# Expert stage of a hierarchical MoE step: both gate and up products first, then both down products

## The chip, the cores and the metric

One core of a Trainium2 chip runs the whole program. Its compute engines are TensorE (matmuls and transposes, called PE in the profile), VectorE (DVE), ScalarE (ACT) and GpSimd (POOL); SyncE (SP) issues most transfers, which run on the core's 16 DMA engines. Each engine works through its own queue in order, and the queues meet at semaphores. The metric is the device time of one execution in microseconds.

## The reference, cut to what matters

The reference is one layer of a hybrid decoder trunk: attention and a gated DeltaNet side by side, a merge, and then a mixture of experts over 1024 prompt rows and 8 sample rows of width 1024. Each row goes to 2 of 32 experts. The assignments are sorted by expert into blocks, and every block runs the SwiGLU of its expert, all in float32:

```python
D_MODEL, N_EXPERTS, D_EXPERT, TOP_K_IN_GROUP = 1024, 32, 512, 2

def block_ffn(args):
    xblk, e = args
    return (jax.nn.silu(xblk @ w_gate[e]) * (xblk @ w_up[e])) @ w_down[e]
...
yb = lax.map(block_ffn, (xb, blk_e)).reshape(P, D)
y = jax.ops.segment_sum(yb.astype(jnp.float32) * row_w[:, None], row_tok, num_segments=N + 1)[:N]
```

Each of w_gate, w_up and w_down is 2 MB for one expert.

## The kernel before, in words

The program runs its stages one after another; `stage_experts` is the last but one, between the routing and the combination of the rows. Routing leaves a list of blocks in pairs: a heavy block of up to 128 rows (p = 0) and a light block of up to 64 rows (p = 1), each with its expert. In the profiled execution there are 16 pairs. Every engine runs its own loop over the pairs, and all order comes from semaphores, written out by hand.

**Weights.** A ring in SBUF has six slots of 2 MB: gate, up and down of the heavy block, and the same for the light one. `load_expert` fills one slot with one transfer on SP's queue. The gate and up slots of the first heavy block are loaded during the routing stage. In the loop SP waits for the last matmul that read a slot, and then loads the next pair's expert into it, in the order heavy gate, up, down, light gate, up, down.

**Rows.** GpSimd gathers the rows of a block from DRAM into `x` by an indirect transfer, one pair ahead: as soon as the block's rows have been turned (`turn_x`, `x_turned`), the next gather for the same p goes out.

**TensorE's order for one pair.** Heavy: eight gate matmuls into bank `g_ps`, eight up matmuls into bank `u_ps`. Then four transposes of the light block's rows (`turn_x(1, 0)`), four transposes of the hidden tile (`turn_hid`), four more x transposes (`turn_x(1, 1)`), and eight down matmuls into `y_ps`. Light: gate and up step by step side by side, the gate in columns 0 to 63 of the array into partitions 0 to 63 of `g_ps`, the up in columns 64 to 127 into partitions 64 to 127 of `u_ps`. Then x transposes of the next heavy block, hidden transposes, x transposes, and the light down matmuls, again in two column halves. A float32 matmul appears in the profile as two records, so a burst of eight has 16.

**The other engines.** ScalarE takes Silu of the gate bank into `gated`, VectorE multiplies it with the up bank into `hid` and then copies the turned x (`copy_x`, times the norm's gain) and the turned hidden tile (`hidT`) out of PSUM. ScalarE copies the result banks into `y` and stores them on its own queue.

Of the kernel before, what the change touches and what calls it, by code (L numbers as in the profile page):

```python
# [18 lines left out]
F32 = mybir.dt.float32  # L19
# [3 lines left out]
ALU = mybir.AluOpType  # L23
ACT = mybir.ActivationFunctionType
# [2462 lines left out]
def stage_experts(nc, m):  # L2487

    HEAVY_ROWS, LIGHT_ROWS = P, LIGHT
    rows_of = (HEAVY_ROWS, LIGHT_ROWS)  # L2490
    with ExitStack() as ctx:
        def sb(name, shape, dt=F32):
# [6 lines left out]
        gated = sb("gated", [P, 512])  # L2499
        hid = sb("hid", [P, 512])  # L2500
# [4 lines left out]
        g_ps, u_ps = (ctx.enter_context(nc.psum_tensor("ex_ps_" + n, [P, 512], F32))[:] for n in "gu")  # L2505
        h_ps = ctx.enter_context(nc.psum_tensor("ex_h_turned", [P, 4, P], F32))[:]
        y_ps = ctx.enter_context(nc.psum_tensor("ex_y_ps", [P, 2, 512], F32))[:]
        S = semaphores(nc, m, "ex", "gate_done up_done down_done x_turned xT_ready silu_done hid_ready hid_turned "
                       "hidT_ready y_copied column_ready fetch_next all_stored x_padded")
        g_landed, u_landed, d_landed = m.expert_landed  # L2510
        x_landed, y_stored = ([semaphore(nc, m, f"ex_{n}{p}") for p in range(2)] for n in ("x_landed", "y_stored"))
# [10 lines left out]
        with nc.Block() as block:  # L2522
            @block.sync
            def _(sp):
                n = pairs(CE.SP)

                sp.sem_inc(S["gate_done"], 2)
                sp.sem_inc(S["up_done"], 2)
                sp.sem_inc(S["down_done"], 3)

                sp.wait_ge(x_landed[0], 16)
                sp.wait_ge(x_landed[1], 16)
                heavy, light = expert_of(0, 0), expert_of(0, 1)
                load_expert(sp, m, 2, heavy, 0)
                for w in range(3):
                    load_expert(sp, m, w, light, 1)
                with sp.Fori(1, n) as i:
                    for p in range(2):
                        b = i * 2 + p
                        e = expert_of(i, p)  # L2540
                        for w, (sem, need) in enumerate((("gate_done", b + 1), ("up_done", b + 1),
                                                         ("down_done", b * 2 + 1))):
                            sp.wait_ge(S[sem], need)
                            load_expert(sp, m, w, e, p)

            @block.gpsimd
            def _(pool):
# [13 lines left out]
                with pool.Fori(0, n) as i:  # L2561
                    for p in range(2):
                        b = i * 2 + p
                        pool.wait_ge(S["x_turned"], b * 2 + 2)
                        nc.gpsimd.tensor_copy(column[:, p:p + 1], m.row_token[:, bass.ds(i + (MAXH * p + 1), 1)]
                                              ).then_inc(S["column_ready"], 1)
                        pool.wait_ge(S["column_ready"], b + 3)
# [6 lines left out]
            def _(pe):  # L2574
                n = pairs(CE.PE)

                def turn_x(p, half):
                    for c in range(4):
                        k = 4 * half + c
                        mm = nc.tensor.transpose(x_ps[:, k, :], x[:, p, k::KD], m.ident)  # L2580
                    mm.then_inc(S["x_turned"], 1)

                def turn_hid():
                    for k in range(4):
                        mm = nc.tensor.transpose(h_ps[:, k, :], hid[:, k::4], m.ident)
                    mm.then_inc(S["hid_turned"], 1)

                pe.wait_ge(S["x_padded"], 1)
                pe.wait_ge(x_landed[0], 16)
                turn_x(0, 0)  # L2590
                turn_x(0, 1)
                with pe.Fori(0, n) as i:
                    b = i * 2
                    pe.wait_ge(g_landed[0], i * 16 + 16)
                    pe.wait_ge(S["xT_ready"], b * 2 + 2)
                    pe.wait_ge(S["silu_done"], b + 1)
                    for k in range(KD):
                        mm = nc.tensor.matmul(g_ps, xT[:, 0, k, :], wg[0][:, k, :], start=(k == 0), stop=(k == KD - 1))  # L2598
                    mm.then_inc(S["gate_done"], 1)
# [296 lines left out]
```

## Time and profile before

| what | us |
|---|---|
| median of 3 runs | 3027.55 |
| lowest and highest of them | 3022.26, 3027.72 |
| span of the profiled execution | 3020.9 |
| TensorE busy in the span | 2793.7 (92%) |
| VectorE, ScalarE, GpSimd busy | 938.5, 634.1, 470.4 |

The span runs from the first to the last instruction of the one execution that was profiled; the profile gives no other time for that execution, and the time of a run includes what lies around the span. TensorE's mean granted clock in the span is 0.957. A busy TensorE includes the modelled tails of its matmuls, which overlap the next ones.

### The profile page before, as it was taken

The page shows a single profiled execution, that of the slowest core. Times are in us where ns is not written, and L with a number is a line of the kernel's source. Part 1 is how long each engine was busy: PE and PEld are TensorE (multiplying, and loading weights), DVE is VectorE, ACT ScalarE, POOL GpSimd, SP SyncE. Part 2 cuts the span into 40 slices and gives each one's busy share as a digit, 9 for nine tenths or more (in the row PEclk, how much of TensorE's full clock was granted, in tenths as well). Part 3 has the DMA queues.
Part 4 walks back from the last instruction along what each step waited for, and adds up shares of the span by engine and source line. Part 5 has one row for each costly group of instructions (what it writes and reads, how often), then busy time and mean ns, then how long its engine had stood idle before and what let it go on. Part 6 is the DMA issues. An engine that isn't in the chain of part 4 may idle for free. (4 is left out here: it accounts for less than half of the span.)

```text
span 3020.9 us, 32872 instructions
## 1 busy us (share of the span) xinstructions
PE 2793.7 (92%) x12713; PEld 1906.1 (63%) x12713; DVE 938.5 (31%) x1889; ACT 634.1 (21%) x1392; POOL 470.4 (16%) x492
## 2 busy tenths in 40 slices
PE   7999999999899999999999879999997599999993
PEld 4556677677677777777777668888754344444441
DVE  3454343344334334334334242212113311111113
ACT  2122122122223323323223141111000011111110
POOL 3111211211222222222223010000000000000002
PEclk8999999999999999999999689999998799999997
DMA  6113011312011011011011345550220699999995
GB/s 230 35 53 112 29 60 44 97 53 74 22 29 29 1 29 30 1 30 30 1 30 29 115 154 182 199 182 24 86 70 29 257 414 382 384 384 383 382 382 212
DMA packets 162482, 397.76 MB, mean 132 GB/s; under 512 B 11579, under 2 KB 102971, under 8 KB 150019
## 3 DMA queue, kind: packets, MB, share of 16 engines
q1 hardware_dynamic: 147842, 361.14, 32.9%
q0 software_dynamic: 6176, 21.83, 2.0%
q10 hardware_dynamic: 8336, 13.03, 1.2%
q8 instruction: 88, 1.44, 0.2%
q14 instruction: 40, 0.33, 0.0%
HBM read 323.02 MB, written 73.14 MB: 131 GB/s over the span
## 5 line engine op out<-in xcount | busy, mean ns | idle before, releaser
L483 PE MATMUL at_p<-ring,hT 128*128 128x512 f32 x1152 | 539.2, 615 | 1.3 <-PEq L2755 1.2
L1055 PE MATMUL dn_p<-hT,ring 128*128 128x344 f32 x1536 | 483.2, 459 | 14.5 <-DVE dn_nq L1472 12.0
L483 PEld LDWEIGHTS at_p<-ring,hT 128*128 128x128 f32 x1152 | 304.2, 274 | 167.4 <-issue 90.9
L1055 PEld LDWEIGHTS dn_p<-hT,ring 128*128 128x128 f32 x1536 | 281.3, 193 | 136.2 <-DVE dn_nq L1472 13.5
L1955 PE MATMUL mx_prod<-hT,ring 128*128 128x256 f32 (+1 forms) x1024 | 234.9, 383 | 2.9 <-PEq L2755 2.9
L1955 PEld LDWEIGHTS mx_prod<-hT,ring 128*128 128x128 f32 x1024 | 195.6, 191 | 31.6 <-issue 3.1
L2667 DVE TENSOR_TENSOR ex_hid<-ex_ps_u,ex_gated 128x512 f32<-128x512 f32 (+1 forms) x32 | 22.2, 692 | 508.0 <-PE ex_ps_u L2602 273.4
L1649 POOL TENSOR_TENSOR ring<-ring,dn_level 128x512 f32<-128x512 f32 x96 | 127.1, 1341 | 149.1 <-DVE ring L1491 81.2
L1955 PE MATMUL mx_prod<-oBT,ring 128*128 128x256 f32 (+1 forms) x512 | 119.3, 387 | 10.6 <-DMA ring<-in_w_out_b 10.6
L1631 POOL TENSOR_SCALAR ring<-ring,conv_w 128x1024 f32<-128x1024 f32 x24 | 71.9, 2996 | 337.2 <-ACT ring L1279 337.2
L2614 PE MATMUL ex_y_ps<-ring,ex_hidT 128*128 128x512 f32 x256 | 114.1, 598 | 6.6 <-DVE ex_hidT L2670 6.6
L2598 PE MATMUL ex_ps_g<-ring,ex_xT 128*128 128x512 f32 x256 | 116.3, 608 | 0.9 <-DVE ex_xT L2654 0.9
L1955 PEld LDWEIGHTS mx_prod<-oBT,ring 128*128 128x128 f32 x512 | 99.0, 194 | 25.8 <-DMA ring<-in_w_out_b 11.0
L1451 DVE SCALAR_TENSOR_TENSOR ring<-ring,conv_w 128x1024 f32<-128x1024 f32 x72 | 98.5, 1368 | 49.2 <-POOL ring L1631 48.8
L2626 PE MATMUL ex_ps_g<-ring,ex_xT 128*64 128x512 f32 x256 | 113.3, 595 | 0.0
L2626 PE MATMUL ex_ps_u<-ring,ex_xT 128*64 128x512 f32 x256 | 113.3, 595 | 0.0
L848 ACT ACTIVATE oBT<-oBT,at_orow 128x128 f32<-128x128 f32 (+1 forms) x192 | 84.7, 442 | 133.5 <-DVE at_orow L660 133.5
L2602 PE MATMUL ex_ps_u<-ring,ex_xT 128*128 128x512 f32 x256 | 112.5, 592 | 0.0
L587 PEld LDWEIGHTS at_p<-at_kv,oBT 128*128 128x128 f32 x560 | 78.5, 197 | 53.3 <-issue 28.0
L2693 ACT ACTIVATE ex_y<-ex_y_ps 128x512 f32<-128x512 f32 (+1 forms) x64 | 38.1, 595 | 338.8 <-PE ex_y_ps L2614 244.5
L1561 DVE TENSOR_TENSOR dn_Tt<-dn_Tt,dn_x 128x512 f32<-128x512 f32 x96 | 66.1, 688 | 125.9 <-PE dn_x L1180 125.9
L669 DVE COPY oBT<-at_p 128x256 f32<-128x256 f32 (+1 forms) x96 | 52.3, 545 | 168.3 <-PE at_p L571 167.8
(439 smaller groups left out, 3772.3 us busy)
## 6 DMA issues: line engine op xcount, KB each, us to landing
ring<-in_w_e_gate SPq DMA_DIRECT2D x32, 2048.0 KB, 11.7
ring<-in_w_e_up SPq DMA_DIRECT2D x32, 2048.0 KB, 14.8
ring<-in_w_e_down SPq DMA_DIRECT2D x32, 2048.0 KB, 13.8
y_scratch<-tails SPq DMA_DIRECT2D x16, 2048.0 KB, 8.3
ring<-in_w_in SPq DMA_DIRECT2D x13, 2048.0 KB, 14.5
ring<-in_w_in SPq DMA_DIRECT2D x32, 512.0 KB, 7.1
mx_w_a<-in_w_out_a SPq DMA_DIRECT2D x32, 256.0 KB, 2.9
y_scratch<-ex_y ACTq DMA_DIRECT2D x16, 512.0 KB, 8.8
```

The lines of the kernel that those rows point to most:

```text
L483: mm = nc.tensor.matmul(bank, perm_tokens(m.hT, g, t, k), weights[:, k, :], start=(k == 0), stop=(k == KD - 1))
L587: mm = nc.tensor.matmul(po[:, c:c + E], pT[:, hp % 2, h, blk * P:(blk + 1) * P], kv[:, (a - 1 + blk) % 3, 1, c:c + E], start=(blk == blks[ ...
L848: nc.scalar.activation(prob[:, hp % 2, h, first:2 * P], prob[:, hp % 2, h, first:2 * P], ACT.Exp, bias=orow[:, a % 2, HW + c:HW + c + 1], ...
L1055: mm = nc.tensor.matmul(bankp[j][:, 0:C3], weights[:, k, WPOS[part], :], m.hT[:, k, j * C3:(j + 1) * C3], start=(k == 0), stop=(k == KD - 1))
L1451: ins = nc.vector.scalar_tensor_tensor(out=conv[:, 0:SEQ], in0=raw[:, tap:tap + SEQ], scalar=m.conv_w[:, cw, tap:tap + 1], in1=conv[:, 0:SEQ],
L1631: nc.gpsimd.tensor_scalar(conv[:, 0:SEQ], raw[:, 0:SEQ], m.conv_w[:, cw, 0:1], None, ALU.mult).then_inc(S["tap0"], 1)
L1649: nc.gpsimd.tensor_tensor(half(Us, u), half(U_, u), bcast(level[:, 1 + lev, :].unsqueeze(1), [P, 4, P]), ALU.mult).then_inc(S["Us_ready"], 1)
L1955: mm = nc.tensor.matmul(prod[:, 3 * (n % 2) + i, 0:width], w[:, k, cols], src[:, k, start:start + width], start=(k == 0), stop=(k == KD - 1))
L2598: mm = nc.tensor.matmul(g_ps, xT[:, 0, k, :], wg[0][:, k, :], start=(k == 0), stop=(k == KD - 1))
L2602: mm = nc.tensor.matmul(u_ps, xT[:, 0, k, :], wu[0][:, k, :], start=(k == 0), stop=(k == KD - 1))
L2614: mm = nc.tensor.matmul(y_ps[:, half, :], hidT[:, 0, k, :], wd[0][:, k, 512 * half:512 * (half + 1)], start=(k == 0), stop=(k == 3))
L2626: mm = nc.tensor.matmul(bank[side, :], xT[:, 1, k, 0:LIGHT], w[:, k, :], start=(k == 0), stop=(k == KD - 1))
```

## The change

The order on TensorE within one pair becomes: heavy gate, heavy up, light gate and up, hidden transposes of the heavy block, all eight x transposes of the next heavy block, heavy down, hidden transposes of the light block, all eight x transposes of the next light block, light down. Both x blocks of the first pair are turned ahead of the loop. The light gate and up write the two partition halves of one new bank, `l_ps`, so that the heavy banks need not be free. `gated` and `hid` get a half for each block. SP reloads the slots in the new order (heavy gate, up, light gate, up, heavy down, light down), and the light gate and up are the first loads of the stage. The counting semaphores are split by block. VectorE and ScalarE follow: the hidden copy comes ahead of both x copies, and both Silus come ahead of the output copies. The diff, cut to its core:

```diff
--- before.py
+++ after.py
...
-        gated = sb("gated", [P, 512])
-        hid = sb("hid", [P, 512])
+        gated, hid = (sb(n, [P, 2, 512]) for n in ("gated", "hid"))
...
-        g_ps, u_ps = (ctx.enter_context(nc.psum_tensor("ex_ps_" + n, [P, 512], F32))[:] for n in "gu")
+        g_ps, u_ps, l_ps = (ctx.enter_context(nc.psum_tensor("ex_ps_" + n, [P, 512], F32))[:] for n in "gul")
...
-        S = semaphores(nc, m, "ex", "gate_done up_done down_done x_turned xT_ready silu_done hid_ready hid_turned "
-                       "hidT_ready y_copied column_ready fetch_next all_stored x_padded")
+        S = semaphores(nc, m, "ex", "column_ready fetch_next all_stored padded")
         g_landed, u_landed, d_landed = m.expert_landed
-        x_landed, y_stored = ([semaphore(nc, m, f"ex_{n}{p}") for p in range(2)] for n in ("x_landed", "y_stored"))
+        x_landed, y_stored, x_turned, xT_ready, gate_done, up_done, silu_done, hid_ready, hid_turned, hidT_ready, \
+            down_done, y_copied = ([semaphore(nc, m, f"ex_{n}{p}") for p in range(2)] for n in
+                                   ("x_landed", "y_stored", "x_turned", "xT_ready", "gate_done", "up_done", "silu_done",
+                                    "hid_ready", "hid_turned", "hidT_ready", "down_done", "y_copied"))
...
                 sp.wait_ge(x_landed[0], 16)
                 sp.wait_ge(x_landed[1], 16)
                 heavy, light = expert_of(0, 0), expert_of(0, 1)
+                load_expert(sp, m, 0, light, 1)
+                load_expert(sp, m, 1, light, 1)
                 load_expert(sp, m, 2, heavy, 0)
-                for w in range(3):
-                    load_expert(sp, m, w, light, 1)
+                load_expert(sp, m, 2, light, 1)
                 with sp.Fori(1, n) as i:
-                    for p in range(2):
-                        b = i * 2 + p
-                        e = expert_of(i, p)
-                        for w, (sem, need) in enumerate((("gate_done", b + 1), ("up_done", b + 1),
-                                                         ("down_done", b * 2 + 1))):
-                            sp.wait_ge(S[sem], need)
-                            load_expert(sp, m, w, e, p)
+                    heavy, light = expert_of(i, 0), expert_of(i, 1)
+                    sp.wait_ge(gate_done[0], i)
+                    load_expert(sp, m, 0, heavy, 0)
+                    sp.wait_ge(up_done[0], i)
+                    load_expert(sp, m, 1, heavy, 0)
+                    sp.wait_ge(gate_done[1], i)
+                    load_expert(sp, m, 0, light, 1)
+                    sp.wait_ge(up_done[1], i)
+                    load_expert(sp, m, 1, light, 1)
+                    sp.wait_ge(down_done[0], i * 2)
+                    load_expert(sp, m, 2, heavy, 0)
+                    sp.wait_ge(down_done[1], i * 2)
+                    load_expert(sp, m, 2, light, 1)
...
-                        pool.wait_ge(S["x_turned"], b * 2 + 2)
+                        pool.wait_ge(x_turned[p], i * 2 + 2)
...
-                pe.wait_ge(S["x_padded"], 1)
+                        mm = nc.tensor.transpose(h_ps[:, k, :], hid[:, p, k::4], m.ident)
+                    mm.then_inc(hid_turned[p], 1)
+
+                pe.wait_ge(S["padded"], 2)
                 pe.wait_ge(x_landed[0], 16)
-                turn_x(0, 0)
-                turn_x(0, 1)
+                turn_x(0)
+                pe.wait_ge(x_landed[1], 16)
+                pe.wait_ge(xT_ready[0], 2)
+                turn_x(1)
                 with pe.Fori(0, n) as i:
-                    b = i * 2
                     pe.wait_ge(g_landed[0], i * 16 + 16)
-                    pe.wait_ge(S["xT_ready"], b * 2 + 2)
-                    pe.wait_ge(S["silu_done"], b + 1)
+                    pe.wait_ge(xT_ready[0], i * 2 + 2)
+                    pe.wait_ge(hid_ready[0], i + 1)
                     for k in range(KD):
                         mm = nc.tensor.matmul(g_ps, xT[:, 0, k, :], wg[0][:, k, :], start=(k == 0), stop=(k == KD - 1))
-                    mm.then_inc(S["gate_done"], 1)
+                    mm.then_inc(gate_done[0], 1)
                     pe.wait_ge(u_landed[0], i * 16 + 16)
                     for k in range(KD):
                         mm = nc.tensor.matmul(u_ps, xT[:, 0, k, :], wu[0][:, k, :], start=(k == 0), stop=(k == KD - 1))
-                    mm.then_inc(S["up_done"], 1)
-                    pe.wait_ge(x_landed[1], i * 16 + 16)
-                    turn_x(1, 0)
-                    pe.wait_ge(S["hid_ready"], b + 1)
-                    turn_hid()
-                    turn_x(1, 1)
-                    pe.wait_ge(S["hidT_ready"], b + 1)
+                    mm.then_inc(up_done[0], 1)
+
+                    pe.wait_ge(g_landed[1], i * 16 + 16)
+                    pe.wait_ge(u_landed[1], i * 16 + 16)
+                    pe.wait_ge(xT_ready[1], i * 2 + 2)
+                    pe.wait_ge(hid_ready[1], i + 1)
+                    for k in range(KD):
+                        for side, w, sem in ((low, wg[1], gate_done[1]), (high, wu[1], up_done[1])):
+                            mm = nc.tensor.matmul(l_ps[side, :], xT[:, 1, k, 0:LIGHT], w[:, k, :],
+                                                  start=(k == 0), stop=(k == KD - 1))
+                            if k == KD - 1:
+                                mm.then_inc(sem, 1)
+
+                    pe.wait_ge(hid_ready[0], i + 2)
+                    turn_hid(0)
+                    pe.wait_ge(x_landed[0], i * 16 + 32)
+                    turn_x(0)
+                    pe.wait_ge(hidT_ready[0], i + 1)
                     pe.wait_ge(d_landed[0], i * 16 + 16)
-                    pe.wait_ge(S["y_copied"], b * 2 + 1)
+                    pe.wait_ge(y_copied[1], i * 2 + 2)
                     for half in range(2):
                         for k in range(4):
                             mm = nc.tensor.matmul(y_ps[:, half, :], hidT[:, 0, k, :],
                                                   wd[0][:, k, 512 * half:512 * (half + 1)],
                                                   start=(k == 0), stop=(k == 3))
-                        mm.then_inc(S["down_done"], 1)
-
-                    b = i * 2 + 1
-                    pe.wait_ge(g_landed[1], i * 16 + 16)
-                    pe.wait_ge(u_landed[1], i * 16 + 16)
-                    pe.wait_ge(S["xT_ready"], b * 2 + 2)
-                    pe.wait_ge(S["silu_done"], b + 1)
-                    for k in range(KD):
-                        for side, bank, w, sem in ((low, g_ps, wg[1], "gate_done"), (high, u_ps, wu[1], "up_done")):
-                            mm = nc.tensor.matmul(bank[side, :], xT[:, 1, k, 0:LIGHT], w[:, k, :],
-                                                  start=(k == 0), stop=(k == KD - 1))
-                            if k == KD - 1:
-                                mm.then_inc(S[sem], 1)
-                    pe.wait_ge(x_landed[0], i * 16 + 32)
-                    turn_x(0, 0)
-                    pe.wait_ge(S["hid_ready"], b + 1)
-                    turn_hid()
-                    turn_x(0, 1)
-                    pe.wait_ge(S["hidT_ready"], b + 1)
+                        mm.then_inc(down_done[0], 1)
+
+                    pe.wait_ge(hid_ready[1], i + 2)
+                    turn_hid(1)
+                    pe.wait_ge(x_landed[1], i * 16 + 32)
+                    pe.wait_ge(xT_ready[0], i * 2 + 4)
+                    turn_x(1)
+                    pe.wait_ge(hidT_ready[1], i + 1)
                     pe.wait_ge(d_landed[1], i * 16 + 16)
-                    pe.wait_ge(S["y_copied"], b * 2 + 1)
+                    pe.wait_ge(y_copied[0], i * 2 + 2)
                     for k in range(4):
                         for half, side in enumerate((low, high)):
                             mm = nc.tensor.matmul(y_ps[side, half, :], hidT[:, 1, k, 0:LIGHT],
                                                   wd[1][:, k, 512 * half:512 * (half + 1)],
                                                   start=(k == 0), stop=(k == 3))
                             if k == 3:
-                                mm.then_inc(S["down_done"], 1)
+                                mm.then_inc(down_done[1], 1)
...
-                nc.vector.memset(x[high, 1, :], 0.0).then_inc(S["x_padded"], 1)
+                nc.vector.memset(x[high, 1, :], 0.0).then_inc(S["padded"], 1)
+                nc.vector.memset(hid[high, 1, :], 0.0).then_inc(S["padded"], 1)
                 n = pairs(CE.DVE)
+                dve.sem_inc(hid_ready[0], 1)
+                dve.sem_inc(hid_ready[1], 1)
...
-                copy_x(0, 0, 1)
-                copy_x(0, 1, 2)
+                                            ).then_inc(xT_ready[p], 1)
+
+                for p in range(2):
+                    copy_x(p, 0, 1)
+                    copy_x(p, 1, 2)
                 with dve.Fori(0, n) as i:
                     for p in range(2):
-                        b = i * 2 + p
                         r = rows_of[p]
+                        up = u_ps if p == 0 else l_ps[high]
                         side = slice(0, P) if p == 0 else high
-                        dve.wait_ge(S["up_done"], b + 3)
-                        dve.wait_ge(S["silu_done"], b + 2)
-                        nc.vector.tensor_tensor(hid[0:r], u_ps[side], gated[side], ALU.mult).then_inc(S["hid_ready"], 1)
-                        copy_x(1 - p, 0, b * 2 + 3)
-                        dve.wait_ge(S["hid_turned"], b + 1)
-                        nc.vector.tensor_copy(hidT[:, p, :, 0:r], h_ps[:, :, 0:r]).then_inc(S["hidT_ready"], 1)
-                        copy_x(1 - p, 1, b * 2 + 4)
+                        dve.wait_ge(up_done[p], i + 1)
+                        dve.wait_ge(silu_done[p], i + 1)
+                        nc.vector.tensor_tensor(hid[0:r, p], up, gated[side, p], ALU.mult).then_inc(hid_ready[p], 1)
+                        dve.wait_ge(hid_turned[p], i + 1)
+                        nc.vector.tensor_copy(hidT[:, p, :, 0:r], h_ps[:, :, 0:r]).then_inc(hidT_ready[p], 1)
+                        copy_x(p, 0, i * 2 + 3)
+                        copy_x(p, 1, i * 2 + 4)
...
+                    act.wait_ge(gate_done[0], i + 1)
+                    nc.scalar.activation(gated[:, 0], g_ps, ACT.Silu).then_inc(silu_done[0], 1)
+                    act.wait_ge(gate_done[1], i + 1)
+                    nc.scalar.activation(gated[high, 1], l_ps[low], ACT.Silu).then_inc(silu_done[1], 1)
...
-                        act.wait_ge(S["gate_done"], b + 3)
-                        if p == 0:
-                            nc.scalar.activation(gated, g_ps, ACT.Silu).then_inc(S["silu_done"], 1)
-                        else:
-                            nc.scalar.activation(gated[high], g_ps[low], ACT.Silu).then_inc(S["silu_done"], 1)
                         act.wait_ge(y_stored[p], i * 16 + 1)
                         for half in range(2):
                             side = slice(0, P) if p == 0 else (low, high)[half]
-                            act.wait_ge(S["down_done"], b * 2 + half + 4)
+                            act.wait_ge(down_done[p], i * 2 + half + 1)
                             nc.scalar.activation(y[0:r, p, 512 * half:512 * (half + 1)], y_ps[side, half, :], ACT.Copy
-                                                 ).then_inc(S["y_copied"], 1)
-                        act.wait_ge(S["y_copied"], b * 2 + 3)
+                                                 ).then_inc(y_copied[p], 1)
+                        act.wait_ge(y_copied[p], i * 2 + 2 + 2 * p)
```

## Rows read from the trace of the kernel before

**Rows 1.** Windows: length, busy of PE, PEld, DVE, ACT, POOL, then PEclk, DMA share, GB/s

```profile
2380.26:2417.20 36.94, 35.08 (x111) 15.58 (x113) 4.55 (x8) 2.38 (x4) 2.61 (x5) 0.94 0.99 396
...
2863.70:2900.73 37.03, 35.21 (x123) 15.39 (x121) 4.55 (x8) 4.85 (x7) 2.26 (x4) 1.00 0.98 383
...
2391.00:2502.00 111.00, 105.51 (x361) 46.13 (x360) 13.65 (x24) 14.55 (x21) 6.77 (x12) 1.00 1.01 413
2502.00:2937.00 435.00, 413.14 (x1419) 180.68 (x1419) 54.59 (x96) 55.13 (x80) 27.13 (x48) 1.00 0.97 381
```

**Rows 2.** TensorE's waits from 2382 to 2976 us: total, times, longest

```profile
PE ex_h_turned L2585 <- DVE ex_hid L2667: 20.2, 32, 0.8
PE ex_y_ps L2614 <- DVE ex_hidT L2670: 6.6, 16, 0.4
```

**Rows 3.** TensorE's timeline over one pass: start, us, what, idle before

```profile
2863.70 7.13 PE L2598 MATMUL ex_ps_g<-ring,ex_xT 128*128 128x512 f32 x16
2870.67 7.03 PE L2602 MATMUL ex_ps_u<-ring,ex_xT 128*128 128x512 f32 x16
2877.54 0.60 PE L2580 MATMUL ex_x_turned<-ident,ex_x 128*128 128x128 f32 x4
2878.58 0.75 PE L2585 MATMUL ex_h_turned<-ident,ex_hid 128*128 128x128 f32 x4 [0.43 <-DVE ex_hid L2667]
2879.16 0.61 PE L2580 MATMUL ex_x_turned<-ident,ex_x 128*128 128x128 f32 x4
2880.18 7.13 PE L2614 MATMUL ex_y_ps<-ring,ex_hidT 128*128 128x512 f32 x16 [0.41 <-DVE ex_hidT L2670]
2887.24 0.64 PE L2626 MATMUL ex_ps_g<-ring,ex_xT 128*64 128x512 f32 x1
2887.25 0.64 PE L2626 MATMUL ex_ps_u<-ring,ex_xT 128*64 128x512 f32 x1
...
2894.26 0.71 PE L2580 MATMUL ex_x_turned<-ident,ex_x 128*128 128x128 f32 x4
2895.80 0.75 PE L2585 MATMUL ex_h_turned<-ident,ex_hid 128*128 128x128 f32 x4 [0.83 <-DVE ex_hid L2667]
2896.39 0.61 PE L2580 MATMUL ex_x_turned<-ident,ex_x 128*128 128x128 f32 x4
2897.14 3.65 PE L2640 MATMUL ex_y_ps<-ring,ex_hidT 128*64 128x512 f32 x16
2900.73 7.13 PE L2598 MATMUL ex_ps_g<-ring,ex_xT 128*128 128x512 f32 x16
```

**Rows 4.** VectorE's timeline in the same pass, the hidden copies

```profile
2879.36 0.69 DVE L2670 COPY ex_hidT<-ex_h_turned 128x512 f32<-128x512 f32 x1 [0.51 <-PE ex_h_turned L2585]
...
2896.59 0.42 DVE L2670 COPY ex_hidT<-ex_h_turned 128x256 f32<-128x256 f32 x1
```

**Rows 5.** SP's issues in time; then loads issued at 2389.70, 2413.20, us to landing

```profile
2380.09 0.35 SPq L2251 DMA_DIRECT2D ring<-in_w_e_down  x1
...
2389.70 0.34 SPq L2251 DMA_DIRECT2D ring<-in_w_e_gate  x1
...
2413.20 0.33 SPq L2251 DMA_DIRECT2D ring<-in_w_e_gate  x1
...
ring<-in_w_e_gate SPq DMA_DIRECT2D x1, 2048.0 KB, 21.4
...
ring<-in_w_e_gate SPq DMA_DIRECT2D x1, 2048.0 KB, 15.8
```

**Rows 6.** TensorE's timeline in the attention stage, line 528

```profile
247.77 1.06 PE L528 MATMUL at_p<-at_dkv,at_d_pT 128*32 128x512 f32 x8
```

**Rows 7.** Start of the expert stage, TensorE and VectorE

```profile
2377.46 1.94 PE L2580 MATMUL ex_x_turned<-ident,ex_x 128*128 128x128 f32 x8 [7.65 <-DMA ex_x<-h_scratch,ex_column]
2379.44 0.69 DVE L2654 TENSOR_TENSOR ex_xT<-ex_x_turned,ln 128x512 f32<-128x512 f32 x1 [0.16 <-PE ex_x_turned L2580]
2380.27 9.27 PE L2598 MATMUL ex_ps_g<-ring,ex_xT 128*128 128x512 f32 x16 [0.87 <-DVE ex_xT L2654]
```

More of the change, by code:

```diff
@@ L2487, in stage_experts @@
 def stage_experts(nc, m):
-    HEAVY_ROWS, LIGHT_ROWS = P, LIGHT
-    rows_of = (HEAVY_ROWS, LIGHT_ROWS)
+    rows_of = (P, LIGHT)
     with ExitStack() as ctx:
@@ L2525, in _ @@
                 n = pairs(CE.SP)
-                sp.sem_inc(S["gate_done"], 2)
-                sp.sem_inc(S["up_done"], 2)
-                sp.sem_inc(S["down_done"], 3)
                 sp.wait_ge(x_landed[0], 16)
@@ L2562, in _ @@
                     for p in range(2):
-                        b = i * 2 + p
-                        pool.wait_ge(S["x_turned"], b * 2 + 2)
+                        pool.wait_ge(x_turned[p], i * 2 + 2)
                         nc.gpsimd.tensor_copy(column[:, p:p + 1], m.row_token[:, bass.ds(i + (MAXH * p + 1), 1)]
                                               ).then_inc(S["column_ready"], 1)
-                        pool.wait_ge(S["column_ready"], b + 3)
+                        pool.wait_ge(S["column_ready"], i * 2 + p + 3)
                         pool.sem_inc(S["fetch_next"], 1)
@@ L2575, in _, with turn_x, turn_hid @@
                 n = pairs(CE.PE)
[L2577 to L2583, printed above, removed]
+                def turn_x(p):
+                    for half in range(2):
+                        for c in range(4):
+                            k = 4 * half + c
+                            mm = nc.tensor.transpose(x_ps[:, k, :], x[:, p, k::KD], m.ident)
+                        mm.then_inc(x_turned[p], 1)
+                def turn_hid(p):
                     for k in range(4):
-                        mm = nc.tensor.transpose(h_ps[:, k, :], hid[:, k::4], m.ident)
-                    mm.then_inc(S["hid_turned"], 1)
-                pe.wait_ge(S["x_padded"], 1)
+                        mm = nc.tensor.transpose(h_ps[:, k, :], hid[:, p, k::4], m.ident)
+                    mm.then_inc(hid_turned[p], 1)
+                pe.wait_ge(S["padded"], 2)
                 pe.wait_ge(x_landed[0], 16)
-                turn_x(0, 0)
-                turn_x(0, 1)
+                turn_x(0)
+                pe.wait_ge(x_landed[1], 16)
+                pe.wait_ge(xT_ready[0], 2)
+                turn_x(1)
                 with pe.Fori(0, n) as i:
-                    b = i * 2
                     pe.wait_ge(g_landed[0], i * 16 + 16)
-                    pe.wait_ge(S["xT_ready"], b * 2 + 2)
-                    pe.wait_ge(S["silu_done"], b + 1)
+                    pe.wait_ge(xT_ready[0], i * 2 + 2)
+                    pe.wait_ge(hid_ready[0], i + 1)
                     for k in range(KD):
                         mm = nc.tensor.matmul(g_ps, xT[:, 0, k, :], wg[0][:, k, :], start=(k == 0), stop=(k == KD - 1))
-                    mm.then_inc(S["gate_done"], 1)
+                    mm.then_inc(gate_done[0], 1)
                     pe.wait_ge(u_landed[0], i * 16 + 16)
@@ L2651, in copy_x @@
+                dve.sem_inc(hid_ready[1], 1)
                 def copy_x(p, half, turned):
                     k, r = slice(4 * half, 4 * half + 4), rows_of[p]
-                    dve.wait_ge(S["x_turned"], turned)
+                    dve.wait_ge(x_turned[p], turned)
                     nc.vector.tensor_tensor(xT[:, p, k, 0:r], x_ps[:, k, 0:r],
                                             bcast(m.ln2[:, k].unsqueeze(2), [P, 4, r]), ALU.mult
-                                            ).then_inc(S["xT_ready"], 1)
@@ L2675, in _ @@
                 n = pairs(CE.Activation)
-                act.sem_inc(S["silu_done"], 1)
-                act.sem_inc(S["y_copied"], 1)
+                act.sem_inc(y_copied[1], 2)
                 act.sem_inc(y_stored[0], 1)
```

2 lines of the change are left out of this document (removed).

## Prediction

> **What bounds the kernel now.** The change touches the expert stage alone, so I read that stage: the windows first, to see which resource is full there, then what TensorE waits for, then one pass of its loop in order of time, and last the weight loads. The windows [rows 1] show two resources that are nearly full. In the loop pass from 2863.70 to 2900.73 us TensorE is busy 35.21 of 37.03 us at a granted clock of 1.00 (the 2.4 GHz level), and the DMA share is 0.98 at 383 GB/s. The reader must decide which of the two sets the pace. TensorE's list of waits [rows 2] decides it: from 2382 to 2976 us it waits for VectorE alone, 20.2 and 6.6 us in the two rows that count, and never once for a weight. So TensorE's own order sets 37.03 us a pass, and the DMA engines carry what it asks for: 383 GB/s x 37.03 us = 14.18 MB a pass. How much more they could carry stands in the other window: from 2391 to 2502 us, while the four loads issued together from 2380.09 us [rows 5] were still being worked off, they moved 413 GB/s. At that rate a pass needs 14.18 / 0.413 = 34.3 us. This is the floor that the change meets.
>
> Rows 3 show the pass itself; differences of starts give the pieces. Heavy gate 6.97, heavy up 6.87, four x transposes and the wait for the hidden tile 1.04 (0.43 of it idle), four hidden transposes 0.58, four x transposes and the wait for the copied tile 1.02 (0.41 idle), heavy down 7.06, light gate and up side by side 7.02 (the two column halves start 0.01 us apart), x transposes and wait 1.54 (0.83 idle), hidden transposes 0.59, x transposes 0.75, light down 3.59. They sum to 37.03. The matmul bursts are 31.5 of it; the remaining 5.5 us are two stretches in which transposes and waits alternate. There are 16 passes.
>
> **The change part by part.**
>
> *Order on TensorE.* In the new order the light gate and up run right behind the heavy ones. The Silu and the VectorE product that TensorE waited for then lie under 7 us of matmuls for the heavy half, and under the heavy down, 6.97 us, for the light half. The waits of 0.43 and 0.83 us go. What is late next is the copy of the turned hidden tile: from the first hidden transpose to the first heavy down matmul 1.60 us pass today (2878.58 to 2880.18), most of it the copy of 0.69 us that begins 0.78 us after the first transpose [rows 3, 4]. All eight x transposes now stand in that gap in place of four. Four cost 0.44 us when nothing stops them (0.61 us less the overlap of their tails: the next group starts 0.44 to 0.47 us later in rows 3), so hidden plus x transposes are 0.59 + 0.89 = 1.48 us, still under 1.60: the heavy stretch costs 1.60 us. In the light stretch the copy is shorter (0.42 us; 1.34 us from transpose to matmul today), so the transposes decide: 1.50 us.
>
> The new pass: heavy gate 6.97 + heavy up 6.96 (0.1 more than now, because a switch to 64-column tiles follows, as it does behind the heavy down today) + light gate and up 7.02 + 1.60 + heavy down 6.97 (0.1 less, the switch having moved) + 1.50 + light down 3.59 = 34.61 us. That is 37.03 - 34.61 = 2.42 us less, x 16 = 38.7 us. The bounds of this sum: if the copy hides better and the hand-overs cost nothing, 34.3; if each of the three new hand-overs costs 0.2 us as the worst present ones do, 35.1.
>
> *One bank for the light gate and up.* The trace has no expert matmuls in this form, light gate and up now go to two banks. The nearest row is in the attention stage: line 528 writes four 32-column groups into one bank, and its eight records take 1.06 us in all [rows 6], where eight steps in sequence at the 0.43 us of rows 3 would need 3.4. So column groups of one bank run side by side, and I take the light gate and up at their present 7.02 us. The other end would be full sequence, one more 0.43 us for each of 16 steps, 6.9 us a pass.
>
> *VectorE, ScalarE, GpSimd.* The separate hidden and gated halves, a second memset (while TensorE waits for its first gathered rows) and the counters of their own cost nothing on the path: these engines are busy 4.55, 4.85 and 2.26 us of a pass [rows 1]. VectorE now stands in line at the wait for the hidden transposes with both x copies and the light product behind it; they need 4 x 0.69 us after it, and the light product is wanted only after 7 us of heavy down. If that cover were gone, 2.8 us a pass would be exposed. ScalarE does both Silus before the output copies. The light down waits for the heavy copies; ScalarE is busy 4.85 us a pass in seven instructions, 0.7 us each, and the last copy follows the heavy down directly, so it ends under the 1.50 us of transposes. The row gathers are issued once a pass as now, with some 30 us to land.
>
> *The weight queue.* SP waits and loads in TensorE's new order, so each slot is still refilled as soon as it is free, and has the rest of a pass to land. A pass of 34.61 us asks for 14.18 / 34.61 = 410 GB/s, just under the 413 that the backlog ran at. So the backlog of the start will not clear as it does now, and the loads will land late but in time. The tight place is the light pair of the second pass: heavy gate's refill, issued at 2389.70, lands 21.4 us later at 2411.1, and the fourth load of that round at 2413.20 + 15.8 = 2429.0 [rows 5]. In the new order the fourth load is the light up. TensorE comes to it at 2382.2 + 9.1 (the first gate takes 2.1 us longer, 9.27 against 7.13, at its low clock [rows 3, 7]) + 6.96 + 7.02 + 1.60 + 6.97 + 1.50 + 3.59 + 6.97 + 6.96 = 2432.9 us: 3.9 us of slack, and later rounds gain 34.6 - 34.3 = 0.3 us each. In the first pass the light pair are the first two loads after 2380.09; 4.2 MB at 396 GB/s [rows 1] take 10.6 us, and they are wanted at 2398.
>
> The other bound for this term is 396 GB/s, the rate of the window that contains the start [rows 1]: 14.18 / 0.396 = 35.8 us a pass. I take 34.61, since the 413 is an average over three passes under full load.
>
> The Trainium skill, page "DMA: Bandwidth & Descriptors", section "Where 436 GB/s comes from", says that HBM binds a transfer into SBUF at about 358 GB/s for a core. By it a pass would need an estimated 14.18 / 0.358 = 39.6 us and no reordering could help. The rows already contradict it, since both windows lie above that rate, so the sum goes by the rows.
>
> *Start.* Both x tiles are now turned ahead of the loop. The first turn takes 1.94 us at the low clock (2377.46), its copies end at 2380.13, and the gate starts at 2380.27 [rows 7]. The second turn fits in between, so the gate starts about 1.9 us later. It would be 0.9 us if the first gate then gets the higher clock earlier. I take 1.9. The end of the stage, the light down, its copies and store, stays as it is.
>
> *Sum.* 38.7 - 1.9 = 36.8 us. The profiled span is 3020.9 us, 6.65 below the median of the runs and 1.4 below the fastest; what lies outside it doesn't change. New span 2984.1, new median 3027.55 - 36.8 = **2990.7 us**, 1.2% faster.
>
> **The rivals.**
> *The DMA engines become the bound.* For it: a share of 0.98 already, and only 0.7% between 410 and 413 GB/s. Against it: loads land at 21 us at worst where 27 are free. At 396 GB/s, 35.8 us a pass: (37.03 - 35.8) x 16 - 1.9 = 17.8 us saved, 3009.7; between, at 35.2 us, 3000.2. It decides from a rate below 410.
> *The transfers do not go above what they carry now.* The later window has 381 GB/s at a share of 0.97 [rows 1]. If that were a limit, the pass would stay at 37.0, and the start would cost 1.9: 3029.5 us, no change. Against it stands the 413 over three passes, and the absence of any wait of TensorE for a weight. The skill's HBM rule above would be this case; the trace does not agree with its figure.
> *The shared bank makes the two column halves go in turn.* 6.9 x 16 = 110 us more, 2990.7 + 110 = 3101 us, slower. It decides from 0.43 + 36.8 / 256 = 0.57 us a pair of steps. Against it: rows 6.
> *The gain is smaller by hand-overs* (35.1 us a pass): 2998.5 us; this is the upper part of the forecast.
>
> **How the numbers follow.** Forecast (TensorE still the bound, 34.3 to 35.1 us a pass: 2985 to 2999 us) 0.77; DMA bound, 3000 to 3010 us, 0.13; transfers held at today's rate 0.04; bank in turn 0.04; something that I have not priced on the slow side 0.02. A measurement of this kernel tells about 0.2% (6 us) from no change. Faster by more than that: 0.77 + 0.13 = 0.90; within it 0.04; slower 0.06. The range holds the forecast and the nearer part of the DMA case: 2984 to 3003 us.
>
> **What would show each step.** In the changed profile: a pass of about 34.6 us from heavy gate to heavy gate; no wait of TensorE for the hidden product; 0.1 us or less at the heavy down for the copied tile; light gate and up still 7.0 us with starts 0.01 us apart; DMA share near 1.0 and 405 to 413 GB/s through to the last pass, with landings of 15 to 21 us throughout; the first gate at about 2382 us. The forecast is wrong if TensorE's waits list a weight (then the DMA rate is the pace), if the light steps are 0.86 us apart (the bank), or if the heavy down starts much later than 1.6 us after the hidden transposes.

## The result, and the profile after

The changed kernel takes 2983.64 us (median of 4 runs, 2982.79 to 2987.16), against 3027.22 us in the same comparison; the ratio is 0.9864 with a 95% interval of 0.9852 to 0.9876. The forecast was 2990.7 us, faster, and that is the way it went. The span fell from 3020.9 to 2981.9 us, by 39.0 us, where the sum had 36.8. The medians differ by 43.6 us, 4.6 more than the spans. These two profiles do not show that rest: the first x transposes begin at 2377.46 us in both. In the profiles of the experiments they begin anywhere from 2376.0 to 2383.0 us, with routing and all before it unchanged, so a spread ahead of the stage is the likely place. The median of before moves by itself too: over 25 runs in a later comparison it was 3024.53 us. So from here on passes are compared, start of heavy gate to start of heavy gate.

TensorE's timeline of one late pass of the changed kernel, the counterpart of [rows 3]. Both halves of the light pair now write one tile, so they stand as one row of 32 records:

```profile
2866.42 7.13 PE L2601 MATMUL ex_ps_g<-ring,ex_xT 128*128 128x512 f32 x16
2873.39 7.03 PE L2605 MATMUL ex_ps_u<-ring,ex_xT 128*128 128x512 f32 x16
2880.35 7.09 PE L2614 MATMUL ex_ps_l<-ring,ex_xT 128*64 128x512 f32 x32
2887.37 0.75 PE L2587 MATMUL ex_h_turned<-ident,ex_hid 128*128 128x128 f32 x4
2887.96 1.06 PE L2582 MATMUL ex_x_turned<-ident,ex_x 128*128 128x128 f32 x8
2888.91 7.13 PE L2628 MATMUL ex_y_ps<-ring,ex_hidT 128*128 128x512 f32 x16
2895.88 0.63 PE L2587 MATMUL ex_h_turned<-ident,ex_hid 128*128 128x128 f32 x4
2896.34 1.06 PE L2582 MATMUL ex_x_turned<-ident,ex_x 128*128 128x128 f32 x8
2897.34 3.65 PE L2643 MATMUL ex_y_ps<-ring,ex_hidT 128*64 128x512 f32 x16
2900.92 7.13 PE L2601 MATMUL ex_ps_g<-ring,ex_xT 128*128 128x512 f32 x16
```

No row carries a wait any more, and from heavy gate to heavy gate all passes but the first (35.92) take 34.49 or 34.50 us. The pass is 2900.92 - 2866.42 = 34.50 us (forecast 34.61, before 37.03). The two turning stretches are 2888.91 - 2887.37 = 1.54 and 2897.34 - 2895.88 = 1.46 us (forecast 1.60 and 1.50). The hidden copy of the heavy block now lies under the x transposes and ends at 2888.85 us, 0.06 ahead of the heavy down:

```profile
2888.16 0.69 DVE L2676 COPY ex_hidT<-ex_h_turned 128x512 f32<-128x512 f32 x1 [7.01 <-PE ex_h_turned L2587]
```

All waits of TensorE from 2380 to 2950 us, the counterpart of [rows 2], are one at the start:

```profile
PE ex_x_turned L2582 <- DVE ex_xT L2660: 0.9, 1, 0.9
```

Windows of the changed kernel (columns as in [rows 1]):

```profile
2417.93:2624.93 207.00, 207.00 (x723) 91.27 (x721) 27.27 (x48) 29.09 (x42) 13.56 (x24) 1.00 1.01 422
2866.42:2900.92 34.50, 34.50 (x122) 15.21 (x120) 4.54 (x8) 4.85 (x7) 2.26 (x4) 1.00 1.00 405
```

In six early passes the DMA engines moved 422 GB/s, more than the 413 of [rows 1]; in the late pass they are back to about what TensorE asks for (14.18 MB in 34.50 us are 411). Two loads show the same. First the light gate and up issued at 2404.61 and 2405.04 us, then those issued at 2887.60 and 2888.03 (last number: us to landing):

```profile
ring<-in_w_e_gate SPq DMA_DIRECT2D x1, 2048.0 KB, 21.0
ring<-in_w_e_up SPq DMA_DIRECT2D x1, 2048.0 KB, 25.9
...
ring<-in_w_e_gate SPq DMA_DIRECT2D x1, 2048.0 KB, 8.4
ring<-in_w_e_up SPq DMA_DIRECT2D x1, 2048.0 KB, 15.0
```

The early light up lands at 2405.04 + 25.9 = 2430.9 us. TensorE comes to it at 2431.86, in the timeline whose first rows answer to [rows 7]:

```profile
2382.01 8.55 PE L2601 MATMUL ex_ps_g<-ring,ex_xT 128*128 128x512 f32 x16
2390.41 1.88 PE L2605 MATMUL ex_ps_u<-ring,ex_xT 128*128 128x512 f32 x4
...
2431.86 7.09 PE L2614 MATMUL ex_ps_l<-ring,ex_xT 128*64 128x512 f32 x32
```

So the slack at the tight place is 0.9 us, not 3.9, and it grows from there. The first pass is as tight. The prediction put the light gate and up at 10.6 us together, but the light up, issued at 2380.78 us, lands after 15.6:

```profile
ring<-in_w_e_up SPq DMA_DIRECT2D x1, 2048.0 KB, 15.6
```

That is 2396.4 us, and TensorE comes to the pair at 2397.36: 1.0 us of slack.

### The profile page after: what moved, and what is told of

Read it like the earlier page. It is cut to its first block and busy times, and to the rows that moved or that the text cites. A ratio compares the mean times of both kernels' runs of the same rounds, so it can differ in the third digit from the quotient of the medians.

```text
span 2981.9 us, 32701 instructions
## 1 busy us (share of the span) xinstructions
PE 2784.0 (93%) x12721; PEld 1904.9 (64%) x12721; DVE 939.3 (31%) x1892; ACT 634.1 (21%) x1392; POOL 470.6 (16%) x492
## 5 line engine op out<-in xcount | busy, mean ns | idle before, releaser
L2614 PE MATMUL ex_ps_l<-ring,ex_xT 128*64 128x512 f32 x512 | 113.4, 595 | 0.0
L1172 PE MATMUL dn_x<-ring 128*128 128x128 f32 x768 | 96.1, 277 | 5.0 <-issue 4.2
L1172 PEld LDWEIGHTS dn_x<-ring 128*128 128x128 f32 x768 | 90.0, 192 | 10.6 <-issue 7.8
L2674 DVE TENSOR_TENSOR ex_hid<-ex_ps_u,ex_gated 128x512 f32<-128x512 f32 x16 | 11.1, 692 | 271.1 <-PE ex_ps_u L2605 271.1
```

The costliest lines, as they stand in the source:

```text
L1172: mm = nc.tensor.matmul(x[u][:, c, :], Us[:, 4 * u + c, :], T[:, 4 * u + c, :], start=True, stop=True)
L2614: mm = nc.tensor.matmul(l_ps[side, :], xT[:, 1, k, 0:LIGHT], w[:, k, :], start=(k == 0), stop=(k == KD - 1))
```

## Experiments

Theory: the gain is TensorE's order, and it needs two things at once, matmuls over the hidden product and x transposes over the hidden copy; the bank is free, and the weights arrive in time with a floor below 34.5 us. Rivals: one of the two parts alone gives the gain; the bank or the order of the loads does.

**One bank alone** (before, ratio 0.9999, 0.9990 to 1.0009).

```diff
-  for side, bank, w, sem in ((low, g_ps, wg[1], "gate_done"), (high, u_ps, wu[1], "up_done")):
+  for side, bank, w, sem in ((low, g_ps, wg[1], "gate_done"), (high, g_ps, wu[1], "up_done")):
-  nc.vector.tensor_tensor(hid[0:r], u_ps[side], gated[side], ALU.mult)
+  nc.vector.tensor_tensor(hid[0:r], (u_ps if p == 0 else g_ps)[side], gated[side], ALU.mult)
```

> The kernel before with one part of the change alone: the light gate and up write the two partition halves of the heavy gate's bank in place of two banks. If column halves of one bank run side by side: light gate and up stay at 7.02 us with starts 0.01 us apart, the pass at 37.03 us, and the time is that of the kernel before within 3 us. Rival, that sharing a bank costs something (or gives something): the light steps are longer than 0.43 us; in full sequence the light stretch is 13.9 us and the time 110 us longer.

Its timeline around the light pair:

```profile
2865.30 7.13 PE L2598 MATMUL ex_ps_g<-ring,ex_xT 128*128 128x512 f32 x16
...
2888.84 7.09 PE L2626 MATMUL ex_ps_g<-ring,ex_xT 128*64 128x512 f32 x32
2895.86 0.71 PE L2580 MATMUL ex_x_turned<-ident,ex_x 128*128 128x128 f32 x4
...
2902.32 7.13 PE L2598 MATMUL ex_ps_g<-ring,ex_xT 128*128 128x512 f32 x16
```

The light pair takes 2895.86 - 2888.84 = 7.02 us, the pass 37.02. The shared bank costs nothing and gives nothing by itself. In the change it is a bank of its own, which leaves the heavy banks to the heavy block.

**Hidden transposes first, alone** (before; ratio 1.0009, 0.9999 to 1.0019).

```diff
+  pe.wait_ge(S["hid_ready"], b + 1)
+  turn_hid()
   pe.wait_ge(x_landed[1], i * 16 + 16)
   turn_x(1, 0)
-  pe.wait_ge(S["hid_ready"], b + 1)
-  turn_hid()
   turn_x(1, 1)
...
-  copy_x(1 - p, 0, b * 2 + 3)
   dve.wait_ge(S["hid_turned"], b + 1)
   nc.vector.tensor_copy(hidT[:, p, :, 0:r], h_ps[:, :, 0:r]).then_inc(S["hidT_ready"], 1)
+  copy_x(1 - p, 0, b * 2 + 3)
```

The light half has the same edit.

> The kernel before with one part of the change alone: the hidden transposes first and all eight x transposes behind them, in VectorE's order too, while the order of the matmul bursts stays. Theory (both parts are needed): the hidden product is bare, 1.04 us behind the heavy up and 1.54 behind the light pair as before, then 1.60 and 1.50 us; the turning stretches sum to 5.7 us for 5.5, pass 37.0 to 37.2 us, time 3027 to 3030 us. Rival (the place of the x transposes alone gives the gain): pass about 35 us, time about 2996 us.

Its only repeated wait of TensorE, and in the timeline two starts of heavy gate:

```profile
PE ex_h_turned L2585 <- DVE ex_hid L2667: 37.5, 32, 1.5
```

```profile
2871.91 7.13 PE L2598 MATMUL ex_ps_g<-ring,ex_xT 128*128 128x512 f32 x16
...
2909.16 7.13 PE L2598 MATMUL ex_ps_g<-ring,ex_xT 128*128 128x512 f32 x16
```

The wait for the copy (6.6 us in [rows 2]) is gone, and the wait for the product has grown from 20.2 to 37.5 us, since no x transposes stand in it. The pass is 37.25 us. This part alone gains nothing.

**Bursts back to back, x rows first** (after; ratio to before 0.9954, 0.9937 to 0.9970).

```diff
-  turn_hid(0)
   pe.wait_ge(x_landed[0], i * 16 + 32)
   turn_x(0)
+  turn_hid(0)
```

The light half has the same edit.

> The changed kernel with one edit: in both turning stretches the eight x transposes stand ahead of the four hidden ones. Theory (the gain needs both the matmul burst over the hidden product and the x transposes over the hidden copy): the copies are bare again; the heavy stretch is 0.95 + 1.60 = 2.55 us for 1.54, the light one 0.99 + 1.34 = 2.33 us for 1.46; pass 34.50 + 1.88 = 36.4 us, time 2983.6 + 30 = about 3014 us, and a wait of TensorE for the copied hidden tile of some 0.9 us comes up 32 times. Rival (the back-to-back bursts alone give the gain): pass 34.5 to 34.7 us, time 2984 to 2987 us.

Its repeated waits of TensorE, and two starts of heavy gate:

```profile
PE ex_y_ps L2628 <- DVE ex_hidT L2676: 12.5, 16, 0.8
PE ex_y_ps L2643 <- DVE ex_hidT L2676: 8.3, 16, 0.5
```

```profile
2854.36 7.13 PE L2601 MATMUL ex_ps_g<-ring,ex_xT 128*128 128x512 f32 x16
...
2890.33 7.13 PE L2601 MATMUL ex_ps_g<-ring,ex_xT 128*128 128x512 f32 x16
```

Pass 35.97 us (expected 36.4), 3011.51 us. The bursts with all x rows ahead give 37.03 - 35.97 = 1.06 of the 2.53 us, the transposes' place alone -0.22, both together 2.53. The wait for the product is gone and the wait for the copy is back, so the place of the x transposes is worth 2.53 - 1.06 = 1.47 us a pass behind the new bursts and nothing behind the old ones. This is not yet the bursts with the transposes where they stood before, four ahead of the hidden ones and four behind; that was not run. An estimate: the x transposes and the wait ahead of the hidden ones took 1.04 and 1.54 us in [rows 3], and four unstopped ones take about 0.5 us each time (eight take 0.95 and 1.00 in the changed kernel), so that order would gain some 1.6 of the 2.53 us.

**The old load order** (after; ratio to before 0.9986, 0.9976 to 0.9996).

```diff
+  sp.wait_ge(down_done[0], i * 2)
+  load_expert(sp, m, 2, heavy, 0)
   sp.wait_ge(gate_done[1], i)
   load_expert(sp, m, 0, light, 1)
   sp.wait_ge(up_done[1], i)
   load_expert(sp, m, 1, light, 1)
-  sp.wait_ge(down_done[0], i * 2)
-  load_expert(sp, m, 2, heavy, 0)
```

> The changed kernel with SP's old order in its loop: heavy gate, up, down, then light gate, up, down. The light gate and up are then asked for behind the heavy down, 8.5 us later than their slots come free. Theory (TensorE's order is the gain, and the loads have room): pass 34.5 us in the later part, where loads land in 8 to 15 us and 19 are free; in the first passes, where loads land 21 to 26 us after their issue, TensorE waits for the light up by some 3 to 4 us once or twice; time 2984 to 2992 us. Rival (the order of the loads carries the gain): waits of TensorE for the light weights in every pass, pass about 37 us, time about 3022 us.

The rival came out, nearly: 3021.59 us. TensorE's wait, its timeline, and the three loads issued from 2898.23 us:

```profile
PE ex_ps_l L2614 <- issue: 29.9, 15, 4.8
```

```profile
2441.34 9.91 PE L2614 MATMUL ex_ps_l<-ring,ex_xT 128*64 128x512 f32 x32 [4.78 <-issue]
...
2903.08 7.13 PE L2601 MATMUL ex_ps_g<-ring,ex_xT 128*128 128x512 f32 x16
...
2918.69 7.09 PE L2614 MATMUL ex_ps_l<-ring,ex_xT 128*64 128x512 f32 x32 [1.61 <-issue]
...
2939.25 7.13 PE L2601 MATMUL ex_ps_g<-ring,ex_xT 128*128 128x512 f32 x16
```

```profile
ring<-in_w_e_down SPq DMA_DIRECT2D x1, 2048.0 KB, 9.1
ring<-in_w_e_gate SPq DMA_DIRECT2D x1, 2048.0 KB, 15.0
ring<-in_w_e_up SPq DMA_DIRECT2D x1, 2048.0 KB, 19.4
```

The last pass shown is 36.17 us. TensorE waits ahead of the light pair in 15 passes. The view names no releaser ("issue"), but the light up, issued at 2899.19, lands at 2918.6, and the pair starts at 2918.69. My expectation had compared 19 us of room with the 8 to 15 us of loads in the changed kernel. Here three loads are asked for together, and the light up, the last of them, lands after 19.4 us. The chain then closes on itself: heavy down ends, its load and the light pair go out, the light up lands, the light pair runs, the next heavy down ends. Not all passes are alike. From the third on they take 36.07 to 36.88 us, but for one of 38.46; the second takes 42.16, because TensorE waits 4.78 us and the light pair behind that wait takes 9.84 us in place of 7.02, at a mean granted clock of 0.71 over the pair (between the 1.2 and the 2.4 GHz level). From the first heavy gate to the last it is 551.95 us for 518.91 in the changed kernel. The whole span is longer by another 5.3 us for its late start (2382.74 us).

**The light loads late, but ahead of the heavy down's** (after; ratio to before 0.9865, 0.9849 to 0.9882).

```diff
+  sp.wait_ge(down_done[0], i * 2)
   sp.wait_ge(gate_done[1], i)
   load_expert(sp, m, 0, light, 1)
   sp.wait_ge(up_done[1], i)
   load_expert(sp, m, 1, light, 1)
-  sp.wait_ge(down_done[0], i * 2)
   load_expert(sp, m, 2, heavy, 0)
```

> The changed kernel with SP waiting for the heavy down before it asks for the light gate and up, as in the run with the old load order, but with the heavy down's load behind these two and not ahead of them. It tells apart why that run had a pass of 36.1 us. If the place in the queue did it (one more load of 4.9 us ahead of the pair): the light up lands about 15 us after its issue, TensorE comes to it 18.8 us after, pass 34.5 us once the first passes are over, time 2984 to 2990 us. Rival (the late request itself, 8.5 us, is too late): pass 36 us as in that run, time about 3016 us.

2985.51 us. The three loads issued from 2899.69 us, and two starts:

```profile
ring<-in_w_e_gate SPq DMA_DIRECT2D x1, 2048.0 KB, 9.2
ring<-in_w_e_up SPq DMA_DIRECT2D x1, 2048.0 KB, 15.1
ring<-in_w_e_down SPq DMA_DIRECT2D x1, 2048.0 KB, 19.5
```

```profile
2869.91 7.13 PE L2601 MATMUL ex_ps_g<-ring,ex_xT 128*128 128x512 f32 x16
...
2904.41 5.85 PE L2601 MATMUL ex_ps_g<-ring,ex_xT 128*128 128x512 f32 x13
```

The pass is 34.50 us with the same late request. So the place in the queue did it: one more load, 19.4 - 15.1 = 4.3 us, ahead of the pair. SP's new order in the queue is a part that the gain needs; the earlier request is not. That the order gives nothing by itself was not run: it is argued from [rows 2], where TensorE waits for no weight.

**Half of the light gate and up** (after; ratio to before 0.9808, 0.9792 to 0.9824).

```diff
-  for k in range(KD):
+  for k in range(KD // 2):
...
-                            start=(k == 0), stop=(k == KD - 1))
-      if k == KD - 1:
+                            start=(k == 0), stop=(k == KD // 2 - 1))
+      if k == KD // 2 - 1:
```

> The changed kernel with half of the light gate and up left out (four of eight steps each, so the light rows are not the reference's): TensorE's own pass falls by 3.45 us to 31.05, all transfers stay. It asks where the transfers' floor lies. Theory (14.18 MB a pass at the 422 to 424 GB/s that the changed kernel carried in its first passes): the pass falls to 33.5 us only, TensorE waits for weights in nearly every pass, time about 2983.6 - 16 = 2968 us. Rival 1 (413 GB/s, the rate that the prediction took): pass 34.3 us, time about 2980 us. Rival 2 (no floor near): pass 31.05 us, time about 2928 us.

TensorE's waits from 2390 to 2930 us, the landing of the light up issued at 2869.59 us, one of the windows of 100 us, and two starts of heavy gate:

```profile
PE ex_ps_l L2614 <- issue: 29.2, 15, 2.5
```

```profile
ring<-in_w_e_up SPq DMA_DIRECT2D x1, 2048.0 KB, 29.2
```

```profile
2600.00:2700.00 100.00, 93.14 (x308) 42.65 (x306) 13.63 (x24) 14.54 (x21) 6.80 (x12) 0.99 1.01 422
```

```profile
2849.05 7.13 PE L2601 MATMUL ex_ps_g<-ring,ex_xT 128*128 128x512 f32 x16
...
2882.51 7.13 PE L2601 MATMUL ex_ps_g<-ring,ex_xT 128*128 128x512 f32 x16
```

2965.85 us (expected 2968). TensorE lost 3.45 us of work a pass and the pass shown only 1.04, to 33.46 us. The passes vary from 31.9 to 35.4 us, 33.52 on average from the second to the fifteenth; 14.18 MB at 422 GB/s are 33.6. TensorE waits ahead of the light pair in 15 passes, and the light up above lands at 2898.8 us, just before the next pair at 2898.87. This is the floor of the transfers; the changed kernel stands 1.0 us a pass above it.

**64-row turns, and the hidden turn inside the heavy down** (both after; ratios to before 0.9900, 0.9883 to 0.9916, and 0.9892, 0.9875 to 0.9908). These were tries for a faster kernel. The first transpose of each group keeps its 128 rows.

```diff
-  mm = nc.tensor.transpose(x_ps[:, k, :], x[:, p, k::KD], m.ident)
+  r = rows_of[p] if k else P
+  mm = nc.tensor.transpose(x_ps[:, k, 0:r], x[0:r, p, k::KD], m.ident[0:r, 0:r])
...
   for half in range(2):
+      if half == 1:
+          pe.wait_ge(hid_ready[1], i + 2)
+          turn_hid(1)
...
-  pe.wait_ge(hid_ready[1], i + 2)
-  turn_hid(1)
   pe.wait_ge(x_landed[1], i * 16 + 32)
```

The first edit is in both kernels (for `hid` likewise), the second in the second.

> The changed kernel, but the light block's transposes (seven of eight x, three of four hidden) turn its 64 rows in place of 128. If the columns that move through the array set a transpose's 0.11 us: ten transposes take half, the light turning stretch falls from 1.46 us to the 1.15 to 1.2 us that the hidden copy needs, pass 34.2 us, time about 2979 us. Rival (the load of 128 columns of the turned tile sets it): transposes stay at 0.11 us apart, pass 34.5 us, time 2983 us; a cost of switching the tile's shape would come on top.

> As the run with 64-row turns, and the light block's hidden transposes stand between the two halves of the heavy down, so that their copy lies under four matmuls. If 64-row transposes are faster: the light stretch is x transposes alone, 0.6 us for 1.46, the hidden ones add 0.3 us inside the heavy down, pass about 33.95 us, time about 2975 us. Rival (transposes keep their 0.11 us): hidden 0.47 and x 0.95 us as now, only placed elsewhere, pass 34.5 us, time 2983 us; each more switch between matmuls and transposes may cost 0.1 us, 34.6 us.

The light turning stretch of the first one, beside the stretch of 1.46 us above:

```profile
2871.07 0.77 PE L2589 MATMUL ex_h_turned<-ident,ex_hid 128*128 128x128 f32 x4
2871.78 1.29 PE L2583 MATMUL ex_x_turned<-ident,ex_x 128*128 128x128 f32 x8
2872.99 3.65 PE L2645 MATMUL ex_y_ps<-ring,ex_hidT 128*64 128x512 f32 x16
2876.57 7.13 PE L2603 MATMUL ex_ps_g<-ring,ex_xT 128*128 128x512 f32 x16
```

The hidden transposes take 0.71 us for 0.46 and the x ones 1.21 for 1.00: slower by 0.46, pass 34.95 us (2876.57 less 2841.62), 2995.32 us. With the hidden turn inside the heavy down the pass is 34.96 us (2871.16 less 2836.20), 2992.39 us. The records of the two forms (mean ns of one behind the comma), first in the changed kernel, then in the first of the two:

```profile
L2582 PE MATMUL ex_x_turned<-ident,ex_x 128*128 128x128 f32 x240 | 31.8, 276 | 0.0
```

```profile
L2583 PE MATMUL ex_x_turned<-ident,ex_x 64*128 64x64 f32 x98 | 13.7, 277 | 0.0
```

A record's end is modelled, so its length alone does not give the pace; but the starts of the 64-row transposes lie 0.11 us apart in the trace too, with 0.2 to 0.3 us from the last record of one form to the first of the other. So half the rows save nothing, and the changes of form cost. Neither beats the changed kernel.

## Why the prediction was right, point by point

- *TensorE is the bound and stays it.* Right. TensorE has no wait in the loop, and half_light shows the other bound 1.0 us a pass below.
- *The pass.* Forecast 34.61, measured 34.50: 16 x 2.53 = 40.5 us in place of 38.7. The two terms off are the turning stretches, 0.06 and 0.04 us too long. The prediction's 0.44 us for four x transposes cannot be read from [rows 3], which hold no group of four that nothing stops; eight took 0.95 and 1.00 us where it had 0.89. In the heavy stretch copy and transposes now end nearly together, so which of the two sets it stays open. That the gain comes from both covers is shown by hidden_first_alone (-0.22 us) and x_rows_first (1.06 of 2.53); how much the bursts give with the transposes in their old places is only estimated (1.6).
- *One bank.* Right, and shown alone: 7.02 us in one bank as in two.
- *Start.* Forecast 1.9 us late, measured 2390.41 - 2389.37 = 1.04 at the heavy up. The gate began 1.74 us later, but took 8.40 us to the up in place of 9.10. That is close to the lower bound that the prediction kept, 0.9. Together 40.5 - 1.0 = 39.4 us; the last light down begins 39.3 us earlier than before (2931.84 for 2971.18), and 0.3 us of that is lost behind it.
- *The floor of the transfers.* Mis-sized: 14.18 MB were put at 413 GB/s, 34.3 us, and the backlog was to stay. The engines carry 422, 33.6 us a pass, and the backlog clears: light up lands after 15.0 us in the last rounds for 25.9 in the second. The 413 was read rightly, and it was no thin stretch: the DMA share was 1.01 [rows 1], and the thirds of that window carried 413, 412 and 413 GB/s. At the same share the changed kernel carries 422. So a full share is not one rate; why it was lower before, no run shows.
- *The slack.* 3.9 us were forecast, 0.9 us measured. The fourth load landed at 2430.9, 1.9 us later than the one from which it was read, and TensorE came to it 1.0 us earlier, as the start had cost less. In the first pass the light up had 1.0 us where the prediction had some 7: its loads took 15.6 us to land for 10.6. Nothing stalled, but by a small margin. That the forecast held here is in part luck.
- *The price of the load order* was put at nothing, with the cover named as the rest of a pass. The cover is thinner than that: one load out of place makes most passes 36.1 to 36.9 us and takes nearly the whole gain.
- *The rivals.* The halves in turn, and transfers held at 383, did not occur. The DMA engines as the bound did not either; their rate turned out higher than the rows of before showed.

The median fell further than the forecast, 2983.64 for 2990.7. Of the 7.1 us, 2.2 are these terms (39.0 - 36.8 in the span), 4.6 lie outside these two profiles, probably in the spread of the stage's start between executions, and 0.3 the median of before, which came out lower in the comparison. What lies behind that spread was not tried. So the forecast of the median is nearer to the kernel's own gain than 7.1 us suggests.

## What to carry to other kernels

Two waits that cover one another are priced together: moving work out of one gap uncovers it, so look for a burst that is long enough for one and keep the small work for the other. Cost a stretch by differences of starts and not by listed idle time: the waits of [rows 2] come to 26.8 us, and the pass got shorter by 40.5 us over the 16 passes, because the modelled ends of the last transposes count as busy. In [rows 3] the first four x transposes take 1.04 us to the next start and only 0.43 of it is listed, where four unstopped ones take about 0.5. When compute order changes on slots that are refilled in a queue, the queue's order is part of the change, and what counts is how many loads stand ahead of the one that is needed first.

## What the runs showed of the hardware that was not expected

- The transfers of this stage ran at 422 GB/s over six whole passes of the changed kernel and 413 over three of the kernel before, both at a DMA share of 1.01. A share of 1 does not say that no more can be carried.
- A float32 transpose is issued every 0.11 us (eight in 1.06 us, 0.28 of it the end of the last). Turning 64 rows in place of 128 left that pace and the record's length as they were, 277 ns for 276, and the changes between the two forms added 0.46 us a pass. That the load of the 128 turned columns sets the pace fits this; no run measured it by itself.
- A queue order that is out of step with its consumer keeps nearly every pass at 36.1 to 36.9 us, although the same transfers fit into 33.5.
- After a wait of 4.78 us TensorE's granted clock was 0.71 over the next light pair, which took 9.84 us for 7.02. A late weight so cost more than its wait.
